# Differential attention in a two-block transformer kernel: a new order of steps for scores, values, root and output transpose

## The chip, the cores and the metric

One core of a Trainium2 chip runs the kernel. The metric is the device time of one execution in microseconds (us). Engines are named as in the profile: PE (TensorE matmuls), PEld (its weight loads), DVE (VectorE), ACT (ScalarE), POOL (GpSimd), SP (SyncE).

## The reference, cut to what matters

The kernel computes two transformer blocks over 512 tokens of width 1024. The first block has a state-space branch, a dilated attention and a feed-forward part. The second has a differential attention, a feed-forward part, a forgetting attention and a feed-forward part. Only the differential attention is touched:

```python
q = q.reshape(B, S, A_HEADS, 2, A_HEAD_DIM) * (A_HEAD_DIM ** -0.5)      # 8 heads, two parts of 64
k = k.reshape(B, S, A_HEADS, 2, A_HEAD_DIM)
v = v.reshape(B, S, A_HEADS, 2 * A_HEAD_DIM)
...
for i in range(S // Q_BLOCK):                                            # 4 blocks of 128 queries
    ...
    logits = jnp.einsum('bqhcd,bkhcd->bchqk', q[:, q0:k_end], k[:, :k_end]) + bias[None, None]
    logits = jnp.where(dist >= 0, logits, NEG_INF)
    p = jax.nn.softmax(logits, axis=-1)
    attn = p[:, 0] - lam * p[:, 1]
    outs.append(jnp.einsum('bhqk,bkhe->bqhe', attn, v[:, :k_end]))
o = jnp.concatenate(outs, axis=1)
o = rms_norm(o, subln_g, SUBLN_EPS) * (1.0 - lambda_init)
return o.reshape(B, S, A_HEADS * 2 * A_HEAD_DIM) @ w_o
```

## The kernel before

Every large matmul runs on operands split into a high and a low part, three matmuls for one product. A weight matrix comes in panels of 256 columns and a panel in four slabs of 256 rows; `slab` issues the 12 or 24 matmuls of one slab (L640 for q, k and output projection, L634 for v). POOL splits the slabs ahead of PE.

The differential attention is cut into 32 units, u = 0 to 31: unit u is head u // 4 (a "tile") and query block u % 4, so its rows are 128, 256, 384 or 512 keys wide. Each unit goes through lettered steps, and `order2` returns one list of them. Every engine walks the same list and issues its own share of each step, so the list sets the queue order on every engine; semaphores do the rest:

- S(u): PE, scores of both parts into banks 0 and 1 (L954), after M(u-1) has read them (`sc_ready`).
- M(u): DVE adds the bias and takes the row maximum (L2027, twice, then L2030); ACT takes two exponentials with their sums (L1366).
- D(u): DVE, reciprocals, lambda and the difference `dif` of the two parts (L2037, L2041, L2044).
- T(u): PE transposes `dif` into bank 2 (L995); ACT copies it to `pT` (L1376).
- V(u): PE multiplies `pT` with v into bank 3 (L1010). It waits for ACT's copy, and in the first unit of every second head also for the eviction of that pair's v panel (`evicted`).
- W(u): DVE scales the result into `osb2` (L2058); ACT squares it and sums (L1380).
- Y(n), Z(n), X(n), for head n: ACT takes a root (L1383), which needs another table of functions than the exponential, so a load of 1283 ns stands before it and another before the next exponential; DVE normalizes (L2063); PE transposes the four blocks into bank 2 (L974) and ACT copies them to `oT` (L1386). A later T waits for that copy (`oT_ready`), since it writes the same bank.
- O(n), L(n): ACT and DVE split `oT` into the operand of the output projection (L1390, L1446).
- "slab" and "epi": a slab of the next pair's q, k, v panels or of the output projection `awo`, and a panel's eviction by DVE (for v L1713). They are dealt out among the units: two slabs in a unit at first, then one (in units 4 to 6, 12 to 15, 20 to 23), none in unit 7 nor in 24 and 25, and one slab of `awo` in each of the units 26 to 31, ahead of the next T (in the old list too). In units 24 and 25 `keep_warm` issues 7 matmuls (L741) ahead of T.

Of the kernel before, what the change touches and what calls it, by code (L numbers as in the profile page):

```python
# [15 lines left out]
S = 512  # L16
NB = S // P
D = 1024
# [28 lines left out]
PAIRS = 4  # L47
# [17 lines left out]
K512, K1024, K2816 = ((SLAB,) * (k // P // SLAB) for k in (GW, D, DFF))  # L65
# [164 lines left out]
    TV.append(TV[-1] + _n // 2)  # L230


def order2(names):

    project = "awo" if names[0] == "q2" else "bwo"  # L240
    out = [("S", 0), ("M", 0), ("D", 0)]
    late = []
    for j in range(PAIRS):
        fill = [("slab", (n, j + 1), 0, h) for n in names for h in range(4)] if j < PAIRS - 1 else []
        if j == 0:
            lead, fill = fill[:2], fill[2:]
        for n in range(9 - 2 * (j == 0), len(fill) + 3, 2):
            fill.insert(n, None)
        if j == PAIRS - 1:

            fill = [None] * 2 + [("slab", project, n, k) for k in range(3) for n in range(2)]
        for u in range(8 * j, 8 * j + 8):
            if u < 31:
                out.append(("M", u + 1))

            out += (lead + [("S", 1)]) * (u == 0) + [("W", u - 1)] * (u > 0 and names[0] == "q3") + [("T", u)]
            if u < 30:
                out.append(("S", u + 2))
            out += [("W", u - 1)] * (u > 0 and names[0] != "q3")
            if u % NB == 2 and u > NB and names[0] == "q2":  # L260
                out.append(("Z", (u - 5) // NB))
            if u > 24:
                out.append(("L", u - 25))
            if u < 31:
                out.append(("D", u + 1))
            out += late
            late = []
            done = (u - 5) // NB
            if u % NB == 1 and u > NB and names[0] == "q2":
                out.append(("Y", done))  # L270
            for part in ("V", "X"):
                if part == "X" and u % NB == 2 and u > NB:
                    out.append(("X", done))
                if fill and (j < PAIRS - 1 or part == "X"):
                    t = fill.pop(0)
                    out += [t] * (t is not None)
                    if t is not None and t[1] != project and t[3] == len(K1024) - 1:
                        late = [("epi", t[1], t[2])]
                if part == "V":
                    out.append(("V", u))  # L280
            if u in range(24, 31):
                out.append(("O", u - 24))
    return out + [("W", 31)] + [("Y", 7), ("Z", 7)] * (names[0] == "q2") + [("X", 7), ("O", 7), ("L", 7)]
# [4 lines left out]
def build(nc, I, out):  # L288
    ctx = ExitStack()
    with ctx:  # L290
        def sem(n):
            return ctx.enter_context(nc.semaphore(n))
# [65 lines left out]
        M = r.put("M", [P, 2, HG, P])  # L358
# [26 lines left out]
        for j in range(2):  # L385
# [33 lines left out]
        q2 = [r.put(f"q2_{j}", [P, 2, S]) for j in range(2)]  # L419
# [54 lines left out]
        tr2_done, pT2_act, pT2_dve, pv2_done, o2_stat, o2_rstd, o2_read, ot2_done, oT_ready = (  # L474
            sem(n) for n in ("tr2_done", "pT2_act", "pT2_dve", "pv2_done", "o2_stat", "o2_rstd", "o2_read", "ot2_done", "oT_ready"))
# [10 lines left out]
        W = {n: I[n].rearrange("(c p) n -> p c n", p=P) for n in WEIGHTS}  # L486
# [3 lines left out]
        def wait(eng, s, v):  # L490

            if not isinstance(v, int) or v > 0:
                eng.wait_ge(s, v)
# [118 lines left out]
        def _(pe):  # L612
# [270 lines left out]
            for tok in ATT1:  # L883
                kind, u = tok[0], tok[1]
# [5 lines left out]
                h, qb = u // NB, u % NB  # L890
                j, hh = h // 2, h % 2
# [48 lines left out]
            def attention(names, fox):  # L940
                u_base = 32 * fox

                def scores(u):
                    tile, qb = u // NB, u % NB
                    j, hh = tile // 2, tile % 2
                    width, q0 = (qb + 1) * P, qb * P
                    if qb == 0 and hh == 0:
                        pe.wait_ge(evicted, 2 * (max(PAN[(names[0], j)], PAN[(names[1], j)]) + 1))
                    if u == 0:
                        pe.wait_ge(first_scaled, UNSCALED.index(7 if fox else 3) + 1)  # L950
                    wait(pe, sc_ready, u_base + u)
                    for e in range(2):
                        rows = slice(64 * e, 64 * e + 64)
                        last = nc.tensor.matmul(AUX[:, e, 0:width], q2[j % 2][rows, hh, q0:q0 + P], k2[j % 2][rows, hh, 0:width],  # L954
                                                start=True, stop=True)
                    for e in range(2 * fox):
                        last = nc.tensor.matmul(AUX[:, e, q0:width], ident_bf[:], mask1[:, 2 * S + P:2 * S + 2 * P],
                                                start=False, stop=True, skip_group_check=True)
                    last.then_inc(s2_done, 1)

                tiles = 8 * fox
                for tok in order2(names):
                    kind, u = tok[0], tok[1]
                    if kind == "slab":
                        slab(tok[1], tok[2], tok[3])
                    elif kind == "S":
                        scores(u)
                    elif kind == "X":
                        if fox:
                            pe.wait_ge(o2_read, 32 + 8 * (u + 1))  # L970
                        else:
                            pe.wait_ge(o2_normed, u + 1)
                        for n in range(NB):
                            last = nc.tensor.transpose(AUX[:, 2 + fox, n * P:(n + 1) * P], osb2[:, u % 2, n, :], ident[:])  # L974
                        last.then_inc(ot2_done, 1)
                        tiles += 1
                    elif kind in "TV":
                        tile, qb = u // NB, u % NB
                        j, hh = tile // 2, tile % 2
                        U = u_base + u  # L980
                        if kind == "T":
                            wait(pe, oT_ready, tiles)
                            if fox and u == 0:
                                pe.wait_ge(c_ready, 1)
                            if u in (24, 25):
                                keep_warm(WARM_UNIT, 2 + fox)
                            if fox:
                                wait(pe, exp2, 2 * U + 2)
                                wait(pe, o2_read, 2 * u + 32)
                            else:  # L990
                                pe.wait_ge(r2_step, 3 * u + 3)
                            for e in range(1 + fox):
                                for b in range(qb + 1):
                                    src = sc[:, u % 2, e, b * P:(b + 1) * P] if fox else dif[:, u % 2, b * P:(b + 1) * P]
                                    last = nc.tensor.transpose(AUX[:, 2 + e, b * P:(b + 1) * P], src, ident[:])  # L995
                                last.then_inc(tr2_done, 1)
                        elif kind == "V":
                            pe.wait_ge(pT2_act, U + 1)
                            if qb == 0 and hh == 0:
                                pe.wait_ge(evicted, 2 * (PAN[(names[2], j)] + 1))  # L1000
                            if fox:
                                pe.wait_ge(pT2_dve, u + 1)
                                for e in range(2):
                                    for b in range(qb + 1):
                                        last = nc.tensor.matmul(AUX[:, 2, e * 64:e * 64 + 64], pT[:, e, b, :],  # L1005
                                                                v2[j % 2][:, b, hh * P + e * 64:hh * P + e * 64 + 64], start=b == 0, stop=b == qb)
                            else:
                                wait(pe, o2_read, u)
                                for b in range(qb + 1):
                                    last = nc.tensor.matmul(AUX[:, 3, 0:P], pT[:, u % 2, b, :], v2[j % 2][:, b, hh * P:(hh + 1) * P],  # L1010
                                                            start=b == 0, stop=b == qb)
                            last.then_inc(pv2_done, 1)
# [1148 lines left out]
```

## Time and profile before

| | us |
|---|---|
| three executions | 2528.27, 2529.72, 2531.76 (median 2529.72) |
| the profiled execution: its own time | 2529.91 |
| its span from the first to the last instruction | 2528.1 |
| S(0) to X(7) in that span | 1237.3 to 1432.2 |
| mean granted TensorE clock | 0.996 of full |

The span is what the trace shows; 1.8 us of the execution lie outside it. The stage of the differential attention is 195 us long, 8% of the span.

### The profile page before, as it was taken

The numbers are of one execution on the slowest core, as the hardware profiler recorded it, in microseconds if no ns is written. First come the engines' busy times: TensorE is split into PE (matmuls) and PEld (weight loads), VectorE is DVE, ScalarE is ACT, GpSimd is POOL, SyncE is SP. The second block draws the span as 40 slices with busy tenths as digits, with TensorE's granted clock in tenths as the row PEclk, the third lists the DMA queues.
The fourth block names the chain that finished last, engine by engine and source line by source line (L and its number), as shares of the span: only waits on it lengthen the run. The fifth ranks groups of instructions, "written<-read, shape, count | busy, mean of one in ns | idle before, by whom it ended". The sixth has DMA issues, their size and how long they took to land.

```text
span 2528.1 us, 37044 instructions
## 1 busy us (share of the span) xinstructions
PE 2474.2 (98%) x12705; PEld 2049.7 (81%) x12716; DVE 1346.3 (53%) x2044; ACT 748.2 (30%) x1397; POOL 1618.3 (64%) x1548
## 2 busy tenths in 40 slices
PE   9999999999999999999999899999999999999998
PEld 7888899888878888888878688888877777888886
DVE  7787675435325423311555569883173334788822
ACT  3564552011331211101344434331032222433300
POOL 8756666755447777776544368887763324788874
PEclk9999999999999999999999999999999999999999
DMA  5433434322223333323321123332232212233331
GB/s 164 126 97 97 113 104 130 96 75 69 70 67 121 92 98 98 96 96 96 109 60 63 52 82 96 98 96 97 78 99 67 69 58 65 86 96 98 96 96 63
DMA packets 235792, 229.22 MB, mean 91 GB/s; under 512 B 15809, under 2 KB 228289, under 8 KB 235673
## 3 DMA queue, kind: packets, MB, share of 16 engines
q1 hardware_dynamic: 212224, 204.72, 27.0%
q10 hardware_dynamic: 23448, 22.84, 3.1%
q8 instruction: 83, 1.36, 0.2%
q14 instruction: 37, 0.30, 0.0%
HBM read 225.29 MB, written 4.84 MB: 91 GB/s over the span
## 4 chain that ended last, share of the span: by engine, by line
PE 89%; DVE 6%; ACT 3%; issue 1%; DMA 0%; DVEq 0%; ACTq 0%
PE PS L640 66%; PE PS L634 9%; PE PS L713 3%; PE AUX L954 2%; DVE opA_lo L1448 1%; PE AUX L1005 1%; PE AUX L995 1%; PE AUX L920 1%; PE AUX L901 1%; ACT opA_hi L1081 1%; PE AUX L858 1%; DVE XT L1928 1%; PE AUX L1010 1%; PE AUX L910 0%; PE AUX L747 0%
## 5 line engine op out<-in xcount | busy, mean ns | idle before, releaser
L600 POOL TENSOR_TENSOR wlo<-raw,whi 128x512 fp32r<-128x512 f32 x772 | 1059.0, 1372 | 64.4
L598 POOL TENSOR_SCALAR whi<-raw 128x512 fp32r<-128x512 f32 x772 | 561.1, 727 | 819.2 <-issue 446.8
L640 PE MATMUL PS<-opA_hi,whi 128*128 128x512 f32 x1872 | 744.3, 398 | 7.2 <-DVE opA_lo L1448 3.3
L640 PE MATMUL PS<-opA_hi,wlo 128*128 128x512 f32 x1872 | 730.3, 390 | 0.0
L640 PE MATMUL PS<-opA_lo,whi 128*128 128x512 f32 x1872 | 729.6, 390 | 0.0
L640 PEld LDWEIGHTS PS<-opA_hi,whi 128*128 128x128 f32 x1872 | 352.2, 188 | 93.0 <-issue 10.4
L640 PEld LDWEIGHTS PS<-opA_hi,wlo 128*128 128x128 f32 x1872 | 351.7, 188 | 75.3
L640 PEld LDWEIGHTS PS<-opA_lo,whi 128*128 128x128 f32 x1872 | 352.4, 188 | 70.1 <-issue 1.2
L1953 DVE SCALAR_TENSOR_TENSOR facc<-fu,vec,facc 128x512 f32<-128x512 f32 x176 | 216.8, 1289 | 15.8 <-ACT facc L1338 15.8
L634 PE MATMUL PS<-whi,opA_hi 128*128 128x256 f32 x704 | 205.7, 292 | 0.0
L634 PE MATMUL PS<-wlo,opA_hi 128*128 128x256 f32 x704 | 199.0, 283 | 0.0
L634 PE MATMUL PS<-whi,opA_lo 128*128 128x256 f32 x704 | 198.9, 283 | 0.0
L640 PE MATMUL PS<-hid_hi,whi 128*128 128x512 f32 x480 | 186.7, 389 | 0.0
L640 PE MATMUL PS<-hid_lo,whi 128*128 128x512 f32 x480 | 186.7, 389 | 0.0
L640 PE MATMUL PS<-hid_hi,wlo 128*128 128x512 f32 x480 | 186.7, 389 | 0.0
L634 PEld LDWEIGHTS PS<-whi,opA_hi 128*128 128x128 f32 x704 | 134.6, 191 | 7.5 <-issue 4.9
L634 PEld LDWEIGHTS PS<-whi,opA_lo 128*128 128x128 f32 x704 | 134.8, 191 | 1.4 <-issue 1.2
L634 PEld LDWEIGHTS PS<-wlo,opA_hi 128*128 128x128 f32 x704 | 134.6, 191 | 0.0
L1908 DVE COPY branch<-PS 128x512 f32<-128x512 f32 x32 | 21.0, 687 | 206.0 <-PE PS L640 143.9
L640 PEld LDWEIGHTS PS<-hid_lo,whi 128*128 128x128 f32 x480 | 90.1, 188 | 18.9
L640 PEld LDWEIGHTS PS<-hid_hi,wlo 128*128 128x128 f32 x480 | 90.1, 188 | 18.7
L640 PEld LDWEIGHTS PS<-hid_hi,whi 128*128 128x128 f32 x480 | 90.1, 188 | 18.6
(307 smaller groups left out, 3301.3 us busy)
## 6 DMA issues: line engine op xcount, KB each, us to landing
raw<-in_w_in_dram SPq DMA_DIRECT2D x184, 256.0 KB, 2.7
raw<-in_ffn_w_in_dram SPq DMA_DIRECT2D x176, 256.0 KB, 2.7
raw<-in_ffn_w_out_dram SPq DMA_DIRECT2D x88, 256.0 KB, 2.6
raw<-in_a_w_qkv_dram SPq DMA_DIRECT2D x48, 256.0 KB, 2.7
raw<-in_w_ffn_gate_dram SPq DMA_DIRECT2D x44, 256.0 KB, 2.7
raw<-in_w_ffn_up_dram SPq DMA_DIRECT2D x44, 256.0 KB, 2.7
raw<-in_w_ffn_down_dram SPq DMA_DIRECT2D x44, 256.0 KB, 2.6
acs_row<-acs_dram ACTq DMA_DIRECT2D x16, 512.0 KB, 5.7
```

What stands on the lines that cost most here:

```text
L598: nc.gpsimd.tensor_scalar(whi[slot][:], raw[raw_slot][:], 1.0, 1.0, ALU.mult, ALU.mult).then_inc(w_high, 1)
L600: nc.gpsimd.tensor_tensor(wlo[slot][:], raw[raw_slot][:], whi[slot][:].bitcast(F32), ALU.subtract).then_inc(slab_split, 1)
L634: last = nc.tensor.matmul(psum_tm(key, panel)[:, t, :], a, b[:, c, :], start=t % 2 == 0 and k + n == 0, stop=k == total - 1 and n == 2, sk ...
L640: last = nc.tensor.matmul(psum_fm(key, panel, m), a, b[:, k, :], start=k + n == 0, stop=k == total - 1 and n == 2)
L713: last = nc.tensor.matmul(psum_fm(key, panel, m), a, b[:, n0, :], start=n0 + n == 0, stop=n0 == SLAB * nk - 1 and n == 2)
L858: last = nc.tensor.matmul(AUX[:, 2, h * HD:(h + 1) * HD], M[:, u % 2, h, :], xdt[:, u % 2, h * HD:(h + 1) * HD], start=True, stop=True)
L901: nc.tensor.matmul(AUX[:, bank, 0:width], q1[j][:, 2 * gi + hh, q0:q0 + P], k1[j][:, 2 * gi + hh, k0:k0 + width], start=True, stop=False)
L920: last = nc.tensor.matmul(AUX[:, 2, 0:P], probT[:, n, :], v1[j][:, b, gi * PANEL + hh * P:gi * PANEL + (hh + 1) * P], start=n == 0, stop=n ...
L954: last = nc.tensor.matmul(AUX[:, e, 0:width], q2[j % 2][rows, hh, q0:q0 + P], k2[j % 2][rows, hh, 0:width], start=True, stop=True)
L995: last = nc.tensor.transpose(AUX[:, 2 + e, b * P:(b + 1) * P], src, ident[:])
L1005: last = nc.tensor.matmul(AUX[:, 2, e * 64:e * 64 + 64], pT[:, e, b, :], v2[j % 2][:, b, hh * P + e * 64:hh * P + e * 64 + 64], start=b == ...
L1953: V.scalar_tensor_tensor(facc[:, j, :], fu[:, j, tap:tap + S], col("ffn_conv_w_2", 132 * l + 44 * tap + FT * half + m + 2 * i), facc[:, j, ...
```

## The change

The diff adds a list of its own for the differential attention, `order_maps`; the forgetting attention (`names[0] == "q3"`) keeps the old one. The same steps are issued, in another order. In the new list S(u+2) and M(u+2) stand behind V(u) and W(u), where they stood right behind T(u). W(u) stands behind V(u), ahead of M(u+2), where it stood in the next unit, behind M(u+2). X(n) stands ahead of V(4n+5), where it stood behind V(4n+6); it gets a second wait, for the copy of T(4n+5), because it writes the same bank. Y(n) stands behind T(4n+4), where it stood one unit later, and Z(n) behind M(4n+6). The slabs keep their units.

```diff
+def order_maps(names):
+    out, late = [("S", 0), ("M", 0), ("D", 0)], []
+    for j in range(PAIRS):
...
+        for u in range(8 * j, 8 * j + 8):
+            done = u // NB - 1
+            out.append(("T", u))
+            if u % NB == 0 and u:
+                out.append(("Y", done))
+            if u < 31:
+                out.append(("D", u + 1))
+            if u > 24:
+                out.append(("L", u - 25))
+            out += late
+            late = []
+            for part in ("V", "X"):
+                if fill and (j < PAIRS - 1 or part == "X"):
+                    t = fill.pop(0)
+                    out += [t] * (t is not None)
...
+                if part == "V":
+                    out += [("X", done)] * (u % NB == 1 and u > NB) + [("V", u), ("W", u)]
+                    if u < 30:
+                        out += [("S", u + 2), ("M", u + 2)]
+                    if u % NB == 0 and u:
+                        out.append(("Z", done))
+            if u in range(24, 31):
+                out.append(("O", u - 24))
+    return out + [("Y", 7), ("Z", 7), ("X", 7), ("O", 7), ("L", 7)]
...
+            pe.wait_ge(pT2_act, min(NB * u + NB + 2, 32))
```

Lines of the changed kernel are 42 or 43 higher (L995 becomes L1038, L1010 L1053, L954 L996, L974 L1017, L741 L783, L1366 L1409, L1376 L1419, L1383 L1426, L1380 L1423, L1386 L1429, L1390 L1433).

PE's queue, in the last pair of heads, before, from T(24) to V(26): L995 is T, L954 S, L1010 V, L741 the warming matmuls, L974 X.

```order
L995 MATMUL AUX<-ident,dif 128x128 [waits r2_step]
L954 MATMUL AUX<-k_1_157,q_1_155 128x384 [waits sc_ready]
L954 MATMUL AUX<-k_1_157,q_1_155 128x384
L1010 MATMUL AUX<-v_1_159,pT 128x128 [waits o2_read,evicted,pT2_act]
L741 MATMUL AUX<-mask_83,ident_bf 128x512 [waits oT_ready]
L741 MATMUL AUX<-mask_83,ident_bf 128x512 x6
L995 MATMUL AUX<-ident,dif 128x128 [waits r2_step]
L995 MATMUL AUX<-ident,dif 128x128
L954 MATMUL AUX<-k_1_157,q_1_155 128x512 [waits sc_ready]
L954 MATMUL AUX<-k_1_157,q_1_155 128x512
L1010 MATMUL AUX<-v_1_159,pT 128x128 [waits o2_read,pT2_act]
L1010 MATMUL AUX<-v_1_159,pT 128x128
```

And in the changed kernel, from T(24) to V(25):

```order
L1038 MATMUL AUX<-ident,dif 128x128 [waits r2_step]
L1053 MATMUL AUX<-v_1_159,pT 128x128 [waits o2_read,evicted,pT2_act]
L996 MATMUL AUX<-k_1_157,q_1_155 128x384 [waits sc_ready]
L996 MATMUL AUX<-k_1_157,q_1_155 128x384
L783 MATMUL AUX<-mask_83,ident_bf 128x512 [waits oT_ready]
L783 MATMUL AUX<-mask_83,ident_bf 128x512 x6
L1038 MATMUL AUX<-ident,dif 128x128 [waits r2_step]
L1038 MATMUL AUX<-ident,dif 128x128
L1017 MATMUL AUX<-ident,osb_164 128x128 [waits pT2_act,o2_normed]
L1017 MATMUL AUX<-ident,osb_164 128x128 x3
L1053 MATMUL AUX<-v_1_159,pT 128x128 [waits o2_read,pT2_act]
L1053 MATMUL AUX<-v_1_159,pT 128x128
```

S(26) (width 384) has moved from ahead of V(24) to behind it, and X(5) now stands between T(25) and V(25).

ACT's queue in the same place, before, from the exponentials of unit 26 to the copy of T(26):

```order
L1366 ACTIVATE sc,bstat<-sc,bstat 128x384 [waits negmax2]
L1366 ACTIVATE sc,bstat<-sc,bstat 128x384
L1376 ACTIVATE pT<-AUX 128x256 [waits pv2_done,tr2_done]
L1380 ACTIVATE osq,ostat<-osb_164 128x128 [waits o2_stat,o2_read]
L1383 ACT_TABLE_LOAD
L1383 ACTIVATE ostat<-ostat 128x4 [waits o2_stat]
L1390 ACTIVATE opA_hi<-oT 128x512 [waits oT_ready,slab_done]
L1366 ACT_TABLE_LOAD
L1366 ACTIVATE sc,bstat<-sc,bstat 128x512 [waits negmax2]
L1366 ACTIVATE sc,bstat<-sc,bstat 128x512
L1376 ACTIVATE pT<-AUX 128x384 [waits pv2_done,tr2_done]
```

And in the changed kernel, from the root Y(5) to the copies of T(25) and X(5):

```order
L1426 ACT_TABLE_LOAD
L1426 ACTIVATE ostat<-ostat 128x4 [waits o2_stat]
L1423 ACTIVATE osq,ostat<-osb_164 128x128 [waits o2_stat,o2_read]
L1409 ACT_TABLE_LOAD
L1409 ACTIVATE sc,bstat<-sc,bstat 128x384 [waits negmax2]
L1409 ACTIVATE sc,bstat<-sc,bstat 128x384
L1433 ACTIVATE opA_hi<-oT 128x512 [waits oT_ready,slab_done]
L1419 ACTIVATE pT<-AUX 128x256 [waits pv2_done,tr2_done]
L1429 ACTIVATE oT<-AUX,subg 128x512 [waits ot2_done]
```

The root's pair of table loads now stands around W's square, one unit earlier, and the exponentials of u+2 still stand ahead of the copy of T(u+1).

## Rows read from the trace of the kernel before

**Rows 1.** The page: busy time of PE and PEld, first list.
```profile
PE 2474.2 (98%) x12705; PEld 2049.7 (81%) x12716; DVE 1346.3 (53%) x2044; ACT 748.2 (30%) x1397; POOL 1618.3 (64%) x1548
```
**Rows 2.** Busy time by stretch of the stage: engines, granted clock, DMA share.
```profile
1236.00:1400.00 164.00, 155.49 (x924) 122.73 (x923) 95.14 (x291) 71.63 (x212) 71.44 (x74) 1.00 0.20 62
1400.00:1436.00 36.00, 31.72 (x157) 24.44 (x158) 17.15 (x51) 19.52 (x52) 11.94 (x12) 0.95 0.14 45
```
**Rows 3.** PE's waits, 1236 to 1436: us in total, times, longest.
```profile
PE AUX L995 <- ACT oT L1386: 2.3, 3, 0.8
```
**Rows 4.** Timeline of PE: T(7), V(7), S(10). Start, duration, [idle before].
```profile
1286.21 0.66 PE L995 MATMUL AUX<-ident,dif 128*128 128x128 f32 x4 [0.78 <-ACT oT L1386]
...
1287.55 1.16 PE L1010 MATMUL AUX<-v,pT 128*128 128x128 f32 x8
...
1290.12 0.92 PE L954 MATMUL AUX<-k,q 64*128 64x384 f32 x4 [1.30 <-DVE bstat L2027]
```
**Rows 5.** Critical chain, one slab of q, k or projection: start, us.
```profile
1347.84 2.95 PE PS L640 x12
```
**Rows 6.** ACT in 1236 to 1440, by shape: busy us, mean ns.
```profile
L1366 ACT ACTIVATE sc<-sc,bstat 128x512 f32<-128x512 f32 x16 | 11.4, 715 | 2.2 <-DVE bstat L2030 1.9
...
L1380 ACT ACTIVATE osq<-osb 128x128 f32<-128x128 f32 x32 | 9.6, 301 | 1.5 <-DVE osb L2058 1.4
L1366 ACT ACT_TABLE_LOAD x7 | 9.0, 1283 | 0.1
L1366 ACT ACTIVATE sc<-sc,bstat 128x256 f32<-128x256 f32 x16 | 8.0, 502 | 12.9 <-DVE bstat L2030 12.9
L1366 ACT ACTIVATE sc<-sc,bstat 128x128 f32<-128x128 f32 x16 | 6.2, 391 | 8.9 <-DVE bstat L2030 8.9
...
L1390 ACT ACTIVATE opA_hi<-oT 128x512 fp32r<-128x512 f32 x8 | 5.0, 621 | 0.2
```
**Rows 7.** DVE in 1236 to 1440, by shape: busy us, mean ns.
```profile
L2058 DVE TENSOR_SCALAR osb<-AUX,bstat 128x128 f32<-128x128 f32 x32 | 11.2, 350 | 40.8 <-PE AUX L1010 40.7
...
L2027 DVE CUSTOM_DVE_ANT_0 sc<-AUX,tbias 128x512 f32<-128x512 f32 x16 | 10.4, 684 | 3.9 <-PE AUX L954 3.9
...
L1713 DVE TENSOR_SCALAR v<-PS,rstd_col 128x256 f32<-128x256 f32 x16 | 6.6, 473 | 0.0
...
L2027 DVE CUSTOM_DVE_ANT_0 sc<-AUX,tbias 128x128 f32<-128x128 f32 x16 | 3.9, 284 | 1.3 <-PE AUX L954 1.3
```
**Rows 8.** Timeline of PE and ACT: T(31), its copy, V(31).
```profile
1425.71 0.60 PE L995 MATMUL AUX<-ident,dif 128*128 128x128 f32 x4
...
1426.34 0.60 ACT L1376 ACTIVATE pT<-AUX 128x512 f32<-128x512 f32 x1 [1.78 <-PE AUX L995]
...
1426.99 1.16 PE L1010 MATMUL AUX<-v,pT 128*128 128x128 f32 x8 [0.69 <-ACT pT L1376]
```
**Rows 9.** Timeline of PE: V(23), T(24), V(24), T(25), S(27), V(25), S(28), V(26).
```profile
1388.15 1.06 PE L1010 MATMUL AUX<-v,pT 128*128 128x128 f32 x8
...
1390.55 0.27 PE L995 MATMUL AUX<-ident,dif 128*128 128x128 f32 x1
...
1392.59 0.46 PE L1010 MATMUL AUX<-v,pT 128*128 128x128 f32 x2 [0.92 <-issue]
...
1394.40 0.38 PE L995 MATMUL AUX<-ident,dif 128*128 128x128 f32 x2
1394.71 1.13 PE L954 MATMUL AUX<-k,q 64*128 64x512 f32 x4
1395.77 0.71 PE L1010 MATMUL AUX<-v,pT 128*128 128x128 f32 x4
...
1397.42 0.49 PE L954 MATMUL AUX<-k,q 64*128 64x128 f32 x4 [0.61 <-DVE bstat L2027]
1400.84 1.65 PE L1010 MATMUL AUX<-v,pT 128*128 128x128 f32 x6 [2.93 <-ACT pT L1376]
```
**Rows 10.** PE in one us: busy, granted clock.
```profile
1401.00:1402.00 1.00, 1.00 (x5) 0.50 0.00 0
```

More of the change, by code:

```diff
@@ L230 @@
     TV.append(TV[-1] + _n // 2)
+def order_maps(names):
+    out, late = [("S", 0), ("M", 0), ("D", 0)], []
+    for j in range(PAIRS):
+        fill = [("slab", (n, j + 1), 0, h) for n in names for h in range(4)] if j < PAIRS - 1 else []
+        if j == 0:
+            out += fill[:2] + [("S", 1), ("M", 1)]
+            fill = fill[2:]
+        for n in range(9 - 2 * (j == 0), len(fill) + 3, 2):
+            fill.insert(n, None)
+        if j == PAIRS - 1:
+            fill = [None] * 2 + [("slab", "awo", n, k) for k in range(3) for n in range(2)]
+        for u in range(8 * j, 8 * j + 8):
[13 more added lines that the diff above has]
+                    out += [t] * (t is not None)
+                    if t is not None and t[1] != "awo" and t[3] == len(K1024) - 1:
+                        late = [("epi", t[1], t[2])]
+                if part == "V":
[7 more added lines that the diff above has]
+    return out + [("Y", 7), ("Z", 7), ("X", 7), ("O", 7), ("L", 7)]
 def order2(names):
+    if names[0] == "q2":
+        return order_maps(names)
     project = "awo" if names[0] == "q2" else "bwo"
```

## The prediction

> **What bounds the kernel now.** I read the page first: PE is busy 98% of the span [rows 1], so the kernel is bound by PE, and a change of order can only move PE's idle time or its clock. The stretches of the stage come next: from 1236 to 1400 PE lacks 8.5 of 164 us, from 1400 to 1436 it lacks 4.3 of 36 us, there at a clock of 0.95 [rows 2]. So the stage has little to give: some 12 us of idle PE in 195. Then the waits and the timeline. After an X placed behind V, the next T waits for ACT's copy of X: 2.3 us in three times [rows 3], one of them 0.78 us in front of T(7) [rows 4]. In front of S(10) PE idles 1.30 us because M(9) stands behind an eviction of v on DVE [rows 4]. The long gaps are in the last eight units, where few slabs lie between the steps: V(24) waits 0.92, S(28) 0.61, V(26) 2.93 us for the copy of T(26), and V(31) 0.69 us [rows 8, 9]. The last is the bare price of T, copy, V with nothing between: 1.28 us from start to start [rows 8], against 0.5 that T alone keeps PE.
>
> **Step lengths.** All from rows; where a width has no row I take the point between its neighbours. PE, start to start: a slab 2.9 us [rows 5]; S of width 512 takes 1.06 us (1394.71 to 1395.77), T of two blocks 0.31 (1394.40 to 1394.71) [rows 9]. The rest scales between: S 0.43, 0.64, 0.85, 1.06 and T 0.20, 0.31, 0.42, 0.53 for the four widths, V 0.23, 0.44, 0.67, 0.90, X 0.36. M is twice its L2027 plus 0.15 for the small operation behind [rows 7]: 0.7, 1.0, 1.25, 1.5 us. The exponentials E are twice theirs plus 0.1 for the sum [rows 6]: 0.9, 1.1, 1.3, 1.5. D is 1.0 to 1.3. The copy is 0.3 to 0.6 us [rows 8]; T, copy, V with nothing between is 0.63, 0.85, 1.05, 1.28 from T's start. W is 0.35 on DVE [rows 7] and 0.5 on ACT with its sum [rows 6]. A table load is 1.28 us [rows 6]. The eviction of a v panel is 16 operations in 6.6 us over four panels, so 1.65 us [rows 7].
>
> **The change, part by part.** No instruction is added but one wait; no DMA moves; POOL's and SP's queues are untouched. What changes is what stands between a producer and its reader.
>
> *X ahead of V, Y and Z earlier.* The copy of X(n) now runs under V(4n+5) and S(4n+7), 0.44 + 1.06 us, longer than its 0.78. The waits in front of T(7), T(15), T(23) go. Of S's wait on M (S(2), S(10)) nothing is left either, as M now runs under a slab. With what PE would have overlapped, the gaps that go before V(23) sum to 5.1 us: 0.94 three times, 1.38 at S(10) [rows 3, 4], and 0.9 in two smaller ones at S(2) and V(7).
>
> *S and M behind V.* ACT's queue holds E(u+2) ahead of the copy of T(u+1), in the old list and in the new. Before, S(u+2) was issued a whole V earlier, and S(u+3) also ahead of V(u+1). Now V(u+1) waits for S(u+2), M, E, copy, all since V(u): one chain for each unit. Its length from V(u)'s start, for width w of u+2: V + S end + M + E + copy. With two slabs in a unit PE needs 7 us and the chain 5: hidden. With one slab:
> - V(6), V(14), V(22): 0.44 + 1.13 + 1.5 + 1.5 + 0.5 = 5.2 us against 4.9 on PE: 0.3 each.
> - X(0), X(2), X(4): here Y's second table load stands behind W's square; 0.8 + 0.5 + 1.28 + 1.3 + 0.4 = 4.45 against 4.35: 0.1 each.
> - V(16): it also needs the v panel's eviction, which stands behind D(17) on DVE. From V(15): 1.6 (V, S(17)) + 1.0 (M) + 1.1 (E) + 1.0 (D) + 1.65 = 6.4 us against 4.6 on PE: 1.85. Before, S(17) came a V earlier.
>
> With no slab, V(7): 1.16 + 0.75 + 0.9 + 0.6 = 3.5 from V(6), against 1.6: 1.85. New gaps up to V(23): 0.9 + 0.3 + 1.85 + 1.85 = 4.95 us, for 5.1 that go. S(25) leaves this part (0.64). Part one: -0.8 us.
>
> *The last eight units*, counted from V(23) with the clock at full rate:
> - V(24), behind S(25), M, E, D(25) and the eviction: 1.6 + 1.05 + 1.1 + 1.0 + 1.65 = 6.4. Before 4.44 (1388.15 to 1392.59) [rows 9].
> - V(25), behind V(24), W(24)'s square, table load, E(26), O(0), copy, X(5): 0.9 + 0.5 + 1.28 + 1.3 + 0.6 + 0.4 + 0.4 = 5.4. Before 3.18 [rows 9]. The warming matmuls lie inside.
> - V(26), behind S(27), M, E, O(1), copy: 0.44 + 1.13 + 1.55 + 1.55 + 0.6 + 0.47 = 5.7. Before 5.07 [rows 9].
> - V(27): 0.67 + 0.43 + 2.86 + 1.28 = 5.2 on PE. V(28): 0.90 + 0.64 + 2.86 + 0.63 = 5.0.
> - V(29), X(6) ahead: behind Y(6)'s load, square, second load (to 3.2 us), E(30), O(4), copy, X: 3.2 + 1.3 + 0.6 + 0.4 + 0.4 = 5.9.
> - V(30): 0.44 + 1.13 + 1.55 + 1.55 + 0.6 + 0.5 = 5.8. V(31): 0.67 + 2.86 + 1.28 = 4.8.
>
> Together 44.2 us. Before it is 38.84, from 1388.15 to 1426.99 [rows 8, 9]. Part two: +5.4 us. Behind V(31) both queues hold the same: a slab, W, Y, Z, X.
>
> *The clock.* Before, PE idles 2.93 us in front of V(26) and runs at 0.50 behind it [rows 9, 10]: V(26) takes 1.65 us where 0.9 would do, and V, X and the first slab lose 1.4 us, which is inside the 38.84. In the new list PE idles 3.3 us ahead of V(24) and 3.7 ahead of V(26), both longer. I charge 1.0 us for S(26) at the 1.2 GHz level on the chain to V(25) and 1.1 us behind V(26). Nothing shows that a gap of 2 us (X(5)) does the same. Bounds: nothing if neither gap lowers the clock, up to 3.7 if the lower level lasts twice as long.
>
> *Table loads, row against page.* In the rows a load is 1.28 us and the next operation starts right behind it [rows 6]. The Trainium skill, "ScalarE: Activation LUTs", section "What ACT_TABLE_LOAD costs", gives the same 1283 ns but adds a drain of about 1380 ns for every switch. By that the chains of X(0), X(2), X(4), V(25) and V(29) would each be some 1.4 us longer. The sum goes by the row.
>
> **Sum.** -0.8 + 5.4 + 2.1 = +6.7 us on the profiled execution's 2529.91: 2536.6. Its own time is 0.2 us above the median of three, so 2536.5 against 2529.72.
>
> **The rivals.** A measurement of this kernel can tell 0.2%, 5 us, from no change.
> - *A: the clock holds.* No gap lowers it in a way that counts, or the chains come out some tenths shorter each: +4.6 us, 2534.5, at the edge of what can be told. For it: the clock is at 1.00 up to 1400 [rows 2], through gaps of 0.92 and 1.30 us [rows 4, 9], and only the one of 2.93 us lowers it. Against: both new gaps are longer than that one.
> - *B: the lower clock lasts.* From V(24) to V(26) PE would idle 9 of 11 us but for the warming matmuls, more than in any stretch of the rows, and the lower level could last through the next slab too: 1.6 to 3 us more, 2538 to 2540.
> - *C: faster.* ACT clears its queue in time and only the removed waits are left: 5.1 us go, and 0.6 of the S that S(28) waited for: 2524. This decides at one place: M(8) and E(8) would have to fit between S(8) and T(7)'s end, 0.5 us, and their rows sum to 1.6 [rows 6, 7]. So it needs an order on ACT other than the one the list shows.
> - *D: nothing to tell.* The tail's loss is half of what I work out, because V(24)'s eviction or O stand less in the way: +1 to +4, 2531 to 2534.
> - *E: the page's drain*: five chains, 1.4 us each, 2543.5. The rows show no drain, so a chance of 1 in 100.
>
> **How the numbers follow.** Forecast 0.60 (2534.8 to 2539, centre 2536.5), A 0.16, B 0.10, C 0.05, D 0.08, E 0.01. The range that leaves out C and E and the far ends of B and D is 2532.5 to 2540.5. Slower by over 0.2% (above 2534.8): forecast, B, E and a third of A, 0.75. Within: the rest of A and D, 0.20. Faster: C, 0.05.
>
> **What would show it.** In the profile after: the wait of L1038 (T) for `oT` gone; L1053 (V) waiting for the copy of `pT` or for the v eviction by DVE L1756: about 1.8 us at V(7) and V(16), over 3 at V(24) and V(26); L1017 (X) waiting 2 us at X(5) and 1.2 at X(6); PE idle in the stage 18 us, not 11; the granted clock at 0.5 behind V(24) and V(26). Wrong it would be if DVE or ACT ran M and E ahead of where the list puts them, if V(24) waited under 2 us, or if the stage from V(23) to V(31) took less than 42 us.

## The result, and the profile after

The changed kernel takes 2538.66 us (median of 8 executions), the kernel before 2529.78 (8 executions): 8.9 us more, a ratio of 1.0038 (95% interval 1.0029 to 1.0047). The forecast was 2536.5, in a range of 2532.5 to 2540.5.

First the stretches of the stage, as [rows 2] (the stage is some 10 us longer, so the second stretch is too); the last columns are granted clock, share of the DMA engines and GB/s:

```profile
1236.00:1400.00 164.00, 156.08 (x913) 124.00 (x912) 85.68 (x281) 70.00 (x203) 74.20 (x75) 0.98 0.20 62
1400.00:1444.00 44.00, 35.87 (x171) 25.28 (x169) 23.09 (x62) 23.55 (x61) 12.78 (x12) 0.93 0.10 31
```

The clock is now below 1.00 in both. Next PE's waits from 1236 to 1446 (us in total, times, longest), as [rows 3]:

```profile
PE AUX L1053 <- ACT pT L1419: 8.5, 9, 3.6
PE AUX L1053 <- issue: 5.0, 2, 3.1
PE AUX L1017 <- ACT pT L1419: 1.4, 2, 0.8
```

T's wait for `oT` is gone, and so is S's for M. V waits in their place (L1053), nine times for ACT's copy and twice for something that this view calls "issue". The timeline of PE around V(7), as [rows 4], shows the first of the large waits: S(8) and T(7) start within 1.3 us of V(6), T(7) ends at 1286.47, then nothing runs for 1.82 us.

```profile
1284.53 0.94 PE L1053 MATMUL AUX<-v,pT 128*128 128x128 f32 x6 [0.20 <-ACT pT L1419]
1285.39 0.49 PE L996 MATMUL AUX<-k,q 64*128 64x128 f32 x4
1285.83 0.64 PE L1038 MATMUL AUX<-ident,dif 128*128 128x128 f32 x4
1288.29 1.16 PE L1053 MATMUL AUX<-v,pT 128*128 128x128 f32 x8 [1.82 <-ACT pT L1419]
```

The last units, the places of [rows 9]: first PE, then DVE behind V(23).

```profile
1391.34 1.69 PE L783 MATMUL AUX<-mask,ident_bf 128*128 128x512 bf16 x7
1392.86 0.27 PE L1038 MATMUL AUX<-ident,dif 128*128 128x128 f32 x1
1396.26 0.77 PE L1053 MATMUL AUX<-v,pT 128*128 128x128 f32 x2 [3.13 <-issue]
1396.96 1.65 PE L996 MATMUL AUX<-k,q 64*128 64x384 f32 x4
1398.54 3.17 PE L783 MATMUL AUX<-mask,ident_bf 128*128 128x512 bf16 x7
1401.50 0.63 PE L1038 MATMUL AUX<-ident,dif 128*128 128x128 f32 x2
1402.70 0.69 PE L1017 MATMUL AUX<-ident,osb 128*128 128x128 f32 x4 [0.56 <-ACT pT L1419]
1403.22 0.61 PE L1053 MATMUL AUX<-v,pT 128*128 128x128 f32 x4
1403.76 1.13 PE L996 MATMUL AUX<-k,q 64*128 64x512 f32 x4
1404.82 0.55 PE L1038 MATMUL AUX<-ident,dif 128*128 128x128 f32 x3
1408.95 1.03 PE L1053 MATMUL AUX<-v,pT 128*128 128x128 f32 x6 [3.58 <-ACT pT L1419]
```

```profile
1391.45 0.42 DVE L2070 CUSTOM_DVE_ANT_0 sc<-AUX,tbias 128x256 f32<-128x256 f32 x1 [0.22 <-PE AUX L996]
...
1393.59 0.17 DVE L2080 RECIPROCAL bstat<-bstat 128x2 f32<-128x2 f32 x1 [1.16 <-ACT sc L1409]
...
1394.10 0.48 DVE L2087 SCALAR_TENSOR_TENSOR dif<-sc,bstat 128x256 f32<-128x256 f32 x1
1394.51 1.66 DVE L1756 TENSOR_SCALAR v<-PS,rstd_col 128x256 f32<-128x256 f32 x4
```

What "issue" stands for at V(24) can be read here: M(25) at 1391.45, D(25) from 1393.59, the eviction of the v panel from 1394.51 to 1396.17, and V(24) 0.09 us later. The clock is the third part, PE by stretches of the same trace (us, PE busy, clock):

```profile
1344.00:1350.00 6.00, 6.00 (x22) 0.72 0.15 44
1396.00:1403.00 7.00, 6.17 (x17) 0.51 0.00 0
1409.00:1413.00 4.00, 4.00 (x16) 0.58 0.02 4
1281.00:1292.00 11.00, 8.98 (x62) 1.00 0.16 49
```

It fell to the 1.2 GHz level behind V(16), V(24) and V(26), and not behind V(7).

For the accounts below I use distances between starts on PE's timeline, in us. "Stage" is S(0) to X(7), "first part" S(0) to V(23), "last units" V(23) to V(31). S(25), 0.64 us, lies in the first part where scores stand behind T (before, `old_tail`, `xyz_only`, `hybrid`, `best`, `best_warm`) and in the last units elsewhere.

| kernel | stage | first part | last units |
|---|---|---|---|
| before | 194.30 | 150.89 | 38.84 |
| changed | 203.87 | 151.51 | 47.80 |
| evict_early | 198.29 | 149.49 | 44.23 |
| copy_first | 205.39 | 150.39 | 50.43 |
| both | 196.19 | 147.16 | 44.46 |
| warm_gap | 201.85 | 151.59 | 45.70 |
| old_tail | 196.82 | 154.10 | 38.15 |
| xyz_only | 192.49 | 149.78 | 38.14 |
| smw_only | 211.05 | 158.12 | 48.37 |
| hybrid | 193.14 | 150.42 | 38.15 |
| best | 189.34 | 148.21 | 36.56 |
| best_warm | 189.39 | 148.26 | 36.56 |
| table_early | 205.78 | 153.16 | 48.05 |

The stage grew by 9.6 us and the span by 10.2 (2528.1 to 2538.3), so the rest of the program is the same to 0.6 us. Ahead of S(0) it is 0.95 us longer, where this execution's clock fell once near 1198 us and the other's did not; behind X(7) it is 0.3 us shorter. That the rest agrees so well is luck: over the profiled executions of all the kernels here it takes 2329.7 to 2336.6 us, and the last section shows why.

### The profile page after: what moved, and what is told of

Its sections match the earlier page's. It is cut to its first block, busy times and chain, and to the rows that moved or that the text cites. A ratio compares the mean times of both kernels' runs of the same rounds, so it can differ in the third digit from the quotient of the medians.

```text
span 2538.3 us, 37064 instructions
## 1 busy us (share of the span) xinstructions
PE 2481.3 (98%) x12716; PEld 2051.5 (81%) x12716; DVE 1341.9 (53%) x2044; ACT 751.2 (30%) x1397; POOL 1622.2 (64%) x1548
## 3 DMA queue, kind: packets, MB, share of 16 engines
HBM read 225.29 MB, written 4.84 MB: 91 GB/s over the span
## 4 chain that ended last, share of the span: by engine, by line
PE 89%; DVE 6%; ACT 3%; issue 2%; DMA 0%; ACTq 0%; DVEq 0%
PE PS L682 66%; PE PS L676 9%; PE PS L755 3%; PE AUX L996 2%; PE AUX L1048 1%; PE AUX L1038 1%; DVE opA_lo L1491 1%; PE AUX L962 1%; PE AUX L943 1%; PE AUX L900 1%; DVE XT L1971 1%; PE AUX L1053 1%; ACT opA_hi L1124 1%; PE AUX L952 0%; PE AUX L789 0%
```

## The experiments

First a correction to the section on the change: in the kernel before, M(u+2) did not stand right behind T(u) with S(u+2), but behind V(u), just ahead of T(u+1). So it is S that moved behind V, and W that moved ahead of M.

The theory: in every unit ACT runs the exponentials of unit u+2 ahead of the copy of T(u+1); with S moved behind V, this makes one chain of V(u), S(u+2), M, E, copy, V(u+1) in each unit, and where the v panel is evicted behind D, a longer one. The rival places of the loss: the earlier root and its table loads; the eviction alone; the clock alone. All ratios are against runs of the kernel before on the same chip, whose medians were 2528.3 to 2528.7 us.

**Eviction ahead of D** (`evict_early`):

```diff
+            if late and late[0][1][0] == "v2":
+                out += late
+                late = []
             if u < 31:
                 out.append(("D", u + 1))
```

> The changed kernel, but a v panel's eviction stands ahead of D(u+1) on VectorE, not behind it; nothing else. If the waits of V(16) and V(24) (1.84 and 3.13 us in the changed kernel) are the eviction at the end of the chain S, M, E, D, eviction, the first goes and the second falls to about 1.1 us (the copy of T(24) is ready then), and the lower clock behind both goes with them: 1.8 + 2.0 + 1.4 + 0.7 us, so about 2533 us. If the eviction is not what ends the wait, but the exponentials in front of the copy alone, V(16) and V(24) wait as long as before and the time stays at 2538 to 2539.

Measured: 2533.33 us, ratio 1.0020 (1.0010 to 1.0029). V(16)'s wait is gone and V(24)'s is 0.96 us, now named as the copy. V(16) to V(17) falls from 9.06 to 7.42 us, V(23) to V(24) from 6.54 to 4.38, V(24) to V(25) from 6.96 to 5.51. So the eviction at the end of the chain ended both "issue" waits, and some 5 us of the change's 9 hang on it, as forecast. X(5) now waits 1.90 us for the copy, where it waited 0.56:

```profile
1392.00 1.69 PE L786 MATMUL AUX<-mask,ident_bf 128*128 128x512 bf16 x7
1393.52 0.38 PE L1041 MATMUL AUX<-ident,dif 128*128 128x128 f32 x2
1395.81 0.63 PE L1020 MATMUL AUX<-ident,osb 128*128 128x128 f32 x4 [1.90 <-ACT pT L1422]
```

One thing was not foreseen: behind the same wait at V(7) (1.81 us) the clock fell in this execution, where it had not in the changed kernel. Its PE timeline there:

```profile
1286.98 1.78 PE L1056 MATMUL AUX<-v,pT 128*128 128x128 f32 x8 [1.81 <-ACT pT L1422]
1288.69 1.23 PE L999 MATMUL AUX<-k,q 64*128 64x256 f32 x4
```

The same V(7) took 1.16 us above and the same S(9) 0.70. V(7) to V(8) went from 4.64 to 6.17 us, 1.5 us for one fall.

**Copy ahead of the exponentials** (`copy_first`), on ACT's queue alone:

```diff
+def copy_first(order):
+
+    order = list(order)
+    for u in range(1, 31):
+        m, t = order.index(("M", u + 1)), order.index(("T", u))
+        if m < t:
+            order.insert(t, order.pop(m))
+    return order
...
-                for tok in order2(names):
+                for tok in (order2(names) if fox else copy_first(order2(names))):
```

> The changed kernel, but ScalarE's queue holds the copy of T(u+1) ahead of the exponentials of unit u+2; PE's and VectorE's queues are the same. If the exponentials in front of the copy make the chain of one unit, the waits of V(6), V(14), V(22) go, V(7) waits 0.7 instead of 1.82 us, V(26) about 1 instead of 3.58 (T(26) may wait instead for D(26)), V(30) about 0.7, X(6) 0.4; V(16) and V(24) stay. The stretch from V(23) to V(31) falls from 47.8 to about 42 us and the time to 2532 or 2533. If PE then waits as long for D as it did for the copy (the rival: the chain is only cut at another place), the time stays within 2 us of 2538.7.

Measured: 2541.26 us, ratio 1.0048 (1.0033 to 1.0063), 2.6 us above the changed kernel and so a little outside the 2 us of the rival expectation: no gain at all, and the last units at 50.4 us against 47.8. The waits did change as the theory has it: V(6), V(14), V(22) wait no more, V(7) waits 0.69 and V(26) 1.58 us. But PE's timeline shows where the rest went:

```profile
1401.91 1.13 PE L1006 MATMUL AUX<-k,q 64*128 64x512 f32 x4
1404.68 0.52 PE L1048 MATMUL AUX<-ident,dif 128*128 128x128 f32 x3 [1.65 <-DVE dif L2097]
1406.79 1.44 PE L1063 MATMUL AUX<-v,pT 128*128 128x128 f32 x5 [1.58 <-ACT pT L1429]
```

T(26) now waits 1.65 us for D(26), which comes behind the delayed exponentials, and V(26) then pays the copy. T(7), T(15) and T(23) wait 0.4 us each for D as well. Before V(24), E(25) stands behind the copy of T(24), which stands behind the warming matmuls, so V(24) waits 3.99 us and not 3.13. Two more losses have nothing to do with D: between V(30) and V(31) a slab waits 1.12 us for `opA_lo`, which none did there in the changed kernel (6.20 us against 4.87), and behind V(26) the clock stays low longer (8.50 us to V(27), against 6.96). The rival expectation held in its mechanism: the chain is only cut at another place. The copy behind the exponentials is a symptom; what is short is the lead of the scores.

**Both edits** (`both`):

> Both edits, the eviction of v ahead of D and the copy of T(u+1) ahead of the exponentials of u+2. If both causes are real and separate, their gains add: some 1.8 + 2.0 at V(16) and V(24), 5 to 7 us in the chains and up to 3 us of clock, so 2525 to 2529 us, at or a little below the kernel before. If the two waits are one chain seen twice, the sum is no better than the better of the two, about 2532.

Measured: 2529.92 us, ratio 1.0006 (0.9997 to 1.0016): back at the kernel before, and 1 us above the forecast range. By the stage this is the eviction's gain and the first part's (147.16 us, with no fall of the clock in it; `evict_early` has one in its 149.49). The last units take 44.46 us, as with the eviction alone (44.23), in spite of the other copy order: V(24) to V(25) gains 1.3 us by it (4.17, not 5.51), and the same two losses take it back, at V(26) to V(27) (7.97, not 7.02) and V(30) to V(31) (6.21, not 4.86).

**Warming matmuls in the gaps** (`warm_gap`):

```diff
+WARM_GAP = {16: 6, 24: 13, 26: 15}
...
                         elif kind == "V":
+                            if u in WARM_GAP and not fox:
+                                pe.wait_ge(o2_read, u)
+                                keep_warm(WARM_GAP[u], 3)
                             pe.wait_ge(pT2_act, U + 1)
```

> The changed kernel with matmuls of the warming kind put into three gaps of PE: 6 ahead of V(16), 13 ahead of V(24), 15 ahead of V(26), into the bank that V writes next. The waits themselves stay. If the clock's share is real, the granted clock stays at 1.00 behind these gaps and V(16) to V(17), V(24) to V(25) and V(26) to V(27) get shorter by 1.4, 0.7 and 1.5 us: about 2535 us. If the clock costs nothing beyond the waits, the time stays at 2538 to 2539.

Measured: 2536.12 us, ratio 1.0027 (1.0017 to 1.0036). V(16) to V(17) falls from 9.06 to 7.52, V(24) to V(25) from 6.96 to 5.37, V(26) to V(27) from 6.96 to 5.33: 4.8 us in three places. The clock did not stay up everywhere. It fell in S(27), behind X(5)'s wait, which had grown to 1.76 us, and again at V(7):

```profile
1401.08 0.63 PE L1018 MATMUL AUX<-ident,osb 128*128 128x128 f32 x4 [1.76 <-ACT pT L1423]
1401.55 0.61 PE L1057 MATMUL AUX<-v,pT 128*128 128x128 f32 x4
1402.09 1.81 PE L997 MATMUL AUX<-k,q 64*128 64x512 f32 x4
1403.83 0.90 PE L1039 MATMUL AUX<-ident,dif 128*128 128x128 f32 x3
```

S(27) takes 1.81 us here and 1.13 above. V(25) to V(26) is 6.85 us, against 5.73. So a part of the gain was given back at the next place.

**The old order from unit 23 on** (`old_tail`): S behind T again, M ahead of the next T and W behind it, for u of 23 and more; the rest as changed. In the generator of the list `BEHIND` is the first unit with the old places, `EARLY` the new places of Y, Z, X, `EVICT` the eviction ahead of D; the same generator was used for the next three.

```diff
+BEHIND, EARLY, EVICT = 23, True, False
...
+            mine, nxt = u < BEHIND, u + 1 < BEHIND
+            if u < 31 and not (u - 1 < BEHIND and u > 0):
+                out.append(("M", u + 1)) if u or BEHIND == 0 else None
...
             out.append(("T", u))
...
+            if u < 30 and not mine:
+                out.append(("S", u + 2))
+            if u > 0 and not u - 1 < BEHIND:
+                out.append(("W", u - 1))
```

> The changed kernel up to unit 22; from unit 23 on S(u+2) and M(u+2) stand where the kernel before has them, behind T(u), and W one unit later; Y, Z and X keep their new places. If the loss lies in the last units, with no slab or one, the stretch from V(23) to V(31) falls from 47.8 to 36 to 38 us (before: 38.8, with the waits at T(26) to V(26) of another order), and the time to 2527 to 2529 us, at or below the kernel before; V(16) still waits 1.84 us. If the loss were spread over all units, some 5 us would stay: 2534 us or more.

Measured: 2533.24 us, ratio 1.0018 (1.0009 to 1.0028). The last units are 38.15 us, not 47.80: 9.6 us, as much as the whole stage had grown (0.6 of it is S(25), which is back in the first part). So by the stage the loss lies there. The time did not fall as forecast (2527 to 2529); by itself it is nearer to the rival's 2534. The profiled execution (2535.22 us) is 5.3 us above that of the kernel before. Its stage is 2.5 us longer, since its first part is 154.10 us, with clock falls behind V(7) and V(16), whose waits are still there; outside the stage the time is 2.8 us longer, with 17.0 us at the lower level against 10.3. All ten executions have a mean granted clock of 0.993 or 0.994, where most of the kernel before have 0.996. So the waits left at V(7) and V(16) cost time by the clock; whether they also account for the rest is not shown.

**Only root, normalization and transpose moved** (`xyz_only`, `BEHIND, EARLY, EVICT = 0, True, False`):

> The kernel before with only the root, the normalization and the output transpose at their new places (Y behind T(4n+4) and the W before it, Z one unit earlier, X ahead of V(4n+5)). If the waits for ACT's copy of X were worth what the sum says, the three of 0.94 us go, and the root's two table loads leave the chain of V(26): 2.8 us and up to 4 us, so 2523 to 2527 us. If the table loads only stall another copy (V(25) in place of V(26)), 2.8 us at most: about 2527.

Measured: 2528.53 us, ratio 1.0002 (0.9993 to 1.0011); the stage is 1.8 us shorter than before. V(26)'s wait falls from 2.93 to 1.64 us as the table loads leave its chain, and V(25) to V(26) from 5.07 to 3.69; V(24) to V(25) grows from 3.18 to 4.36, behind the same loads. T(7), T(15), T(23) no longer wait for `oT`, but T(6), T(14), T(22) and T(26) now do, 0.33 us each, and S(10) waits 1.57 for M(9). The gain forecast here, 2.8 us or more, was too large.

**Only scores moved** (`smw_only`, `32, False, False`):

> The changed kernel with root, normalization and output transpose back at their places of before; only S and M stand behind V and W ahead of M. If this part carries the loss, the time is 2538 to 2544 us: the 8.9 us of the whole change and up to 2.8 us for the waits on the copy of X. If the earlier root, whose second table load stands in front of E(26) and E(30), were the cause, the time falls to 2532 to 2534.

Measured: 2544.98 us, ratio 1.0073 (1.0057 to 1.0088), slower than the whole change and a little beyond the range I gave. T(7), T(15) and T(23) wait 1.9 us each for `oT`: the copy of X stands behind exponentials that are late now. So moving the scores carries the loss, and the earlier X is what the new order needs to be no worse than it is. The two halves do not add: 0.5 us for the one and 18.5 for the other by their ratios, against 9.6 for both together.

**Hybrid** (`23, True, True`): the old order from unit 23, and the eviction ahead of D:

> As the run with the old order from unit 23 on, and with the eviction of a v panel ahead of D(u+1). The wait of V(16) goes (1.84 us and what the clock loses behind it), V(24) waits less. If all three causes are separate, the stretch from S(0) to V(23) takes 147.5 to 148 us (before 150.9) and the tail 35 to 37 (before 38.8): 2523 to 2526 us, 0.15 to 0.25% below the kernel before. If the clock falls behind some other wait, up to 1.5 us of it is lost again.

Measured: 2529.00 us, ratio 0.9998 (0.9989 to 1.0007). V(16)'s wait is gone and V(24)'s as well, but X(5) waits 1.56 instead of 0.65 us, so V(23) to V(25) is the same 8.8 us as without the eviction's move. The clock fell behind V(7), whose wait of 1.8 us is the change's own. The forecast of 2523 to 2526 was missed: the first part took 150.42 us, not 147.5 to 148, and 1.5 us of that is this fall; V(22) to V(23), which has S(25) in it again, is 0.9 us longer than in the changed kernel.

**The second v panel's eviction behind M(9)** (`best`): `xyz_only` with this:

```diff
             if u < 31 and not (u - 1 < BEHIND and u > 0):
                 out.append(("M", u + 1)) if u or BEHIND == 0 else None
+            if u == NB + 4:
+                out += held
...
+            held = late if u == NB + 3 else []
+            out += late if not held else []
```

> The kernel before with root, normalization and output transpose at their new places, and the eviction of the second v panel behind M(9). If M(9) behind that eviction is what S(10) waits for (1.57 us in the run with the new places alone), V(7) to V(8) falls from 6.54 to about 5.0 us and the stage from S(0) to X(7) from 192.5 to 191 us: 2526 to 2527 us if the clock falls as often as before. If V(8) then waits for the eviction instead, nothing is gained and the time is that of the new places alone, 2528.5.

Measured: 2522.53 us, ratio 0.9984 (0.9975 to 0.9994), below both kernels and below the forecast of 2526 to 2527. S(10) waits no more, V(7) to V(8) is 4.97 us, and V(8) does not wait for the eviction. The timeline of PE at V(26):

```profile
1396.86 0.49 PE L1024 MATMUL AUX<-k,q 64*128 64x128 f32 x4
1398.98 0.94 PE L1081 MATMUL AUX<-v,pT 128*128 128x128 f32 x6 [1.64 <-ACT pT L1447]
```

V(26) takes 0.94 us here against 1.65 in [rows 9], and the stretch from 1395 to 1404 is at full clock. That makes V(26) to V(27) 4.84 us, not 6.40. The 6.40 are those of `xyz_only`, which has the same waits of 0.65, 0.33 and 1.64 us ahead of V(26):

```profile
1399.51 1.05 PE L1078 MATMUL AUX<-v,pT 128*128 128x128 f32 x6 [1.64 <-ACT pT L1444]
1400.22 0.78 PE L707 MATMUL PS<-opA_hi,whi 128*128 128x512 f32 x1
```

There the clock fell. So of the 3.15 us by which the stage of `best` is shorter, 1.57 are the wait that the edit took away, as forecast, and 1.6 are the clock of this execution, which the edit doesn't explain.

**The same with warming matmuls** (`best_warm`, `WARM_GAP = {24: 3, 26: 7}`):

> The same with warming matmuls in two gaps, 3 ahead of V(24) and 7 ahead of V(26). If the lower clock behind V(26), which the run with the new places alone still shows (V(26) to V(27) 6.40 us), comes from that gap, V(26) to V(27) falls to about 5.1 us and the stage to 189.5 to 190 us: 2525 us. If the clock falls anyway, elsewhere, the time is that of the run without them.

Measured: 2522.61 us, ratio 0.9976 (0.9967 to 0.9985), not to be told from `best`; the forecast was 2525. The stage is the same 189.4 us: V(26)'s gap of 1.64 us had not lowered the clock in the profiled execution of `best` either. Three of the eleven executions of `best` took 2528 to 2530.5 us, at a mean granted clock of 0.994, and none of `best_warm` over 2526.72; that the warming matmuls did this is not shown.

**The table load at once** (`table_early`), in the changed kernel:

```diff
                         A(ostat[:, u % 2, NB:2 * NB], ostat[:, u % 2, 0:NB], ACT.Sqrt, ...)
+                        if u < 7:
+                            A(bstat[:, u % 4, 12 + u // 4:13 + u // 4], ident[:, 0:1], ACT.Exp)
```

> The changed kernel with one exponential of a single column right behind each root, so that the second table load runs at once and not behind W's square. If that load ends the chains of X(0), X(5) and X(6), V(28) to V(29) falls from 5.78 to about 5.0 us and V(24) to V(25) by 0.2 to 0.4; 1 to 1.5 us in all, 2537 to 2538 us. If the load costs the chain nothing, as E waits for M anyway, both intervals stay.

Measured: 2541.31 us, ratio 1.0046 (1.0031 to 1.0062); V(28) to V(29) 5.87 us against 5.78. V(24) to V(25) did fall, from 6.96 to 6.37 us, but there the clock rose again sooner (the 7 warming matmuls took 2.20 us, not 3.17), and E(26) waited for M(26) in both, so the earlier load had no part in it. ACT's timeline around V(28) in the changed kernel shows why nothing was won:

```profile
1420.81 0.28 ACT L1419 ACTIVATE pT<-AUX 128x128 f32<-128x128 f32 x1 [0.43 <-PE AUX L1038]
1421.11 1.28 ACT L1426 ACT_TABLE_LOAD   x1
1422.40 0.21 ACT L1426 ACTIVATE ostat<-ostat 128x4 f32<-128x4 f32 x1
1422.52 0.29 ACT L1423 ACTIVATE osq<-osb 128x128 f32<-128x128 f32 x1
1422.72 0.19 ACT L1423 ACTIVATION_READ_ACCUMULATOR osq<-osb 128x1 f32 x1
1422.92 1.28 ACT L1409 ACT_TABLE_LOAD   x1
1424.21 0.62 ACT L1409 ACTIVATE sc<-sc,bstat 128x384 f32<-128x384 f32 x1
```

W's square does not wait for anything here; the queue is full from the copy of T(28) to E(30), so the order within it is of no matter, and one more exponential only makes it longer. The two loads are in that chain all the same, 2.57 us of it. At V(25) they are in the chain only where the clock is up: in `evict_early` E(26) starts 0.01 us behind the second load's end, in the changed kernel 0.71 us behind it, when M(26) is done.

## Why the prediction was right, point by point

- *The sign and the mechanism* held. The waits moved from T and S to V, at the places named: V(6), V(14), V(22) 0.2 us (forecast 0.3), V(7) 1.82 (1.85), V(16) 1.84 (1.85), V(24) 3.13 (3.3), V(26) 3.58 (3.7). `smw_only` shows that the moved scores carry the loss, and `old_tail` that by the stage nearly all of it lies in the last units, though its time kept 4.6 us of the loss (ratio 1.0018); `evict_early` shows the eviction's share in V(16) and V(24).
- *Part one*, forecast -0.8 us: the first part grew by 0.62, of which 1.6 is the clock behind V(16) (9.06 against 7.42 in `evict_early`). Without it, -1.0. Two terms don't add up as written: those of X(0), X(2), X(4) sum to 4.28 us, below PE's 4.35, so they were nothing and not 0.1 each, and indeed no X ahead of X(5) waits; those of V(6) sum to 5.07 and not 5.2, which gives the 0.2 that was measured. And one part is luck: V(7)'s gap, which lowered the clock by some 1.5 us in five other kernels' executions, did not in this one.
- *Part two*, forecast 44.2 us at full clock: measured 47.80, of which the clock is 1.45 at V(24) to V(25) (against 5.51 in `evict_early`) and 1.6 at V(26) to V(27) (against 5.33 in `warm_gap`). That leaves 44.7, so +5.9 where I had +5.4. The single intervals: V(24) 6.54 (6.4), V(26) 5.73 (5.7), V(28) 5.23 (5.0), V(29) 5.78 (5.9), V(30) 5.73 (5.8), V(31) 4.87 (4.8).
- *The clock* is the term that was mis-sized: 1.6 + 1.45 + 1.6 = 4.7 us where I charged 2.1, 1.0 behind V(24) and 1.1 behind V(26). The largest piece is V(16), which was charged nothing: I wrote of X(5) that nothing shows that a gap of 2 us lowers the clock, and at V(16) one of 1.84 us did. The other two places cost 0.5 us more each. Behind V(24) I took the warming matmuls to lie inside the chain. At the lower level they took 3.17 us instead of 1.69, T(25) came behind them at 1401.50, and it, not the exponentials, was what X(5)'s copy waited for: X(5) waited 0.56 us and not 2. With the clock up, in `evict_early`, it waited 1.90.
- *How the excess adds up.* By the stage, the kernel lost 9.6 us where the sum had 6.7: 2.6 of the difference are the clock, 0.3 the chains. The median lies only 2.2 us above the forecast, since the profiled execution is 1.5 us above its kernel's median.
- *Rival B* had the right mechanism at V(24), the lower level lasting through the whole of V(24) to T(25), but that accounts for some 0.5 us and not for its 1.6 to 3. The time fell just inside its 2538 to 2540 mostly through V(16), which it did not name.
- *Rival A* (the clock holds) and *D* fell. *C* fell too: M(8) and E(8) did not fit between S(8) and T(7)'s end, as the row of 1.82 us shows.
- *Table loads*: the forecast took 1.28 us from the row and nothing for a drain. The rows after agree: the root starts 0.01 us behind the load's end (1421.11 + 1.28 to 1422.40), so the drain of some 1.38 us that the Trainium skill, "ScalarE: Activation LUTs", section "What ACT_TABLE_LOAD costs", adds to a switch is not seen here.
- *PE's idle time in the stage*, forecast 18 us: the gaps sum to 15.5, since X(5) and X(6) waited less.

## What to carry to other kernels

In a list that sets the order of all engines, the lead of a producer is counted in the work that lies between it and its reader on the bound engine: with two slabs in a unit S(u+2) could stand behind V(u) for nothing (V(8) to V(12): 29.67 us, 29.66 before), with none or one it cost 9 us in the last eight units. So a new order has to be worked through at the places with the least filling, and there the whole queue of every engine on the chain counts, an eviction behind the chain included. Moving one instruction of such a chain forward (the copy here) shifts the wait to the next; what helped was to leave the scores early and to take an unrelated eviction out of the way: of D and V in `evict_early`, of M in `best`.

## What the runs showed of the hardware

Where the clock falls is not the same for the same wait. Behind V(7)'s wait of 1.8 us the clock stayed at 1.00 in the changed kernel's profiled execution and fell in those of `evict_early`, `warm_gap`, `old_tail`, `hybrid` and `table_early`, at some 1.5 us each. Behind V(26)'s wait of 1.64 us it fell in `xyz_only`, `old_tail` and `hybrid` and not in `best`. Over the first 2510 us of the span the time at the lower level was 13.7 us in the kernel before, 27.3 in the changed one, 6.8 in `best` and 17.0 in `best_warm` (from the granted clock of stretches of 2 us, each counted with twice what it lacks to 1.00).

Part of this is chance and not of the change's making. Outside the stage all thirteen kernels issue the same steps, and yet that part takes 2329.7 us in `xyz_only`, with 3.4 us at the lower level, and 2336.6 in `old_tail`, with 17.0. Take half the time at the lower level off, since PE runs at about half its rate there (the seven warming matmuls: 3.17 us and not 1.69), and 2327.0 to 2328.8 us are left in all thirteen. So one profiled execution can mislead by up to 7 us as to the whole program, and the accounts above go by the stage.

The same holds between executions of one kernel, whose mean granted clock is on record. In `best` the seven executions of 2520.75 to 2523.38 us have 0.997 or 0.998 and the three of 2528.11 to 2530.48 have 0.994. In the changed kernel the four of 2536.19 to 2537.22 us have 0.995 and the four of 2540.11 to 2542.36 have 0.992 to 0.994. The spread of single executions thus goes with the clock. What decides whether a given gap lowers it stays open.
